# Slabs of v as 512 rows by 1024 columns, the first two brought in quarters that three token tiles follow

### What is the reference?

```python
def spatial_gate_mixer(x, w_in, ln_g, ln_b, w_s, b_s, w_out):
    z = jax.nn.gelu(x @ w_in, approximate=False)
    u, v = jnp.split(z, 2, axis=-1)                       # (B, L, SG_WIDTH) each
    v = layer_norm(v, ln_g, ln_b)
    ...
    mixed = jnp.einsum('gts,bnsgc->bntgc', ws, vp) + bias
    y = (u * mixed) @ w_out
...
    h = rms_norm(x, norm_g[i, 0])
    m, vr = spatial_gate_mixer(h, ...)
    x = x + rms_norm(m, norm_g[i, 1])
    h = rms_norm(x, norm_g[i, 2])
    x = x + rms_norm(swiglu(h, ffn_w13[i], ffn_w2[i]), norm_g[i, 3])
```

### What does the change do?

The four slabs of v become 512 rows by 1024 columns: slabs 0 and 1 hold column blocks 0 and 1, slabs 2 and 3 hold blocks 2 and 3. Slabs 0 and 1 come in quarters of two row chunks. Tiles 0, 1 and 2 take each quarter as it lands, with both column blocks open in six PSUM banks. The x loads of tiles 2, 3, 4 and 6 wait for one quarter each. ScalarE's order of squares and Gelus follows the new order of units, and VectorE's statistics (`bn`) of tiles 0 to 3, blocks 0 and 1, move from the seventh tile to the end of the stage.

```diff
-    for nb in range(4):
-        t.append(("sg_w_in", 0, 0, 8, 2048 + 512 * nb, 512))
+    for c0 in (2048, 3072):
+        for r0 in (0, 512):
+            t.append(("sg_w_in", 0, r0, 4, c0, 1024))
...
+            def v_w(nb, kc):
+
+                return slotk(2 * (nb // 2) + kc // 4)[:, kc % 4, (nb % 2) * 512:(nb % 2) * 512 + 512]
+
+            def v_unit(t, nb):
+                b = take(e, ("v", nb, t), nxt("v", SING6), [(a_gelu, ("v", nb, t))])
+                slab(2 * (nb // 2))
+                slab(2 * (nb // 2) + 1)
+                e.wait_ge(*v_ev.at((1, t)))
+                for kc in range(8):
+                    x = e.matmul(ps(b), hT[:, kc, tcols(t)], v_w(nb, kc), start=kc == 0, stop=kc == 7)
+                x.then_inc(*mm.up(("v", nb, t)))
+
+            def v_part(t, kq):
+
+                if kq % 2 == 0:
+                    e.wait_ge(*landed_quarter[kq // 2].at(kq // 2))
                 else:
+                    e.wait_ge(*landed_slab[kq // 2].at(kq // 2))
                 e.wait_ge(*v_ev.at((1, t)))
+                for nb in range(2):
+                    if kq == 0:
+                        take(e, ("v", nb, t), nxt("v", SING6), [(a_gelu, ("v", nb, t))])
+                    for kc in (2 * kq, 2 * kq + 1):
+                        x = e.matmul(ps(bank["v", nb, t]), hT[:, kc, tcols(t)], v_w(nb, kc), start=kc == 0, stop=kc == 7)
+                    if kq == 3:
+                        x.then_inc(*mm.up(("v", nb, t)))
...
             n1(0)
-            v_unit(0, 0, 0)
+            v_part(0, 0)
             n1(1)
-            v_unit(0, 0, 1)
-            v_unit(1, 0, 0)
+            v_part(1, 0)
+            v_part(0, 1)
+            v_part(1, 1)
+            v_part(0, 2)
+            v_part(1, 2)
             n1(2)
-            v_unit(1, 0, 1)
-            v_unit(2, 0)
+            v_part(2, 0)
+            v_part(2, 1)
+            v_part(2, 2)
+            v_part(0, 3)
+            v_part(1, 3)
             n1(3)
+            v_part(2, 3)
             v_unit(3, 0)
-            v_unit(0, 1)
             n1(4)
-            v_unit(1, 1)
-            v_unit(2, 1)
+            v_unit(3, 1)
             n1(5)
-            v_unit(3, 1)
             for t in range(4, 16):
                 v_unit(t, 0)
...
             for t in range(1, 16):
+                if t < 3:
+                    ev(1, t)
                 if t + 1 < 16:
                     in1(1, t + 1)
-                ev(1, t)
+                if t >= 3:
+                    ev(1, t)
                 if t + 1 < 16:
                     hb1(t + 1)
-                if t == 6:
-                    for u in range(4):
-                        bn(u, 0)
-                        bn(u, 1)
                 if t >= 6:
                     bn(t - 2, 0)
                     bn(t - 2, 1)
-            for t in (14, 15):
+            for t in (14, 15, 0, 1, 2, 3):
                 bn(t, 0)
                 bn(t, 1)
...
-                if i == 0:
-                    e.dma_start(out=dst[:, :, 0:256], in_=src[:, :, 0:256]).then_inc(*landed_half.up("half", 16))
-                    e.dma_start(out=dst[:, :, 256:512], in_=src[:, :, 256:512]).then_inc(*landed_slab[0].up(0, 16))
+                if i < 2:
+                    e.dma_start(out=dst[:, 0:2, :], in_=src[:, 0:2, :]).then_inc(*landed_quarter[i].up(i, 16))
+                    e.dma_start(out=dst[:, 2:4, :], in_=src[:, 2:4, :]).then_inc(*landed_slab[i].up(i, 16))
                     return
...
             for t in range(8):
+                if t == 2:
+                    e.wait_ge(*landed_quarter[0].at(0))
+                if t == 3:
+                    e.wait_ge(*landed_slab[0].at(0))
                 if t == 4:
-                    e.wait_ge(*landed_x[3].at((1, 3)))
+                    e.wait_ge(*landed_quarter[1].at(1))
+                if t == 6:
+                    e.wait_ge(*landed_slab[1].at(1))
                 load_x(1, t)
```

More of the change, by code:

```diff
@@ L268, in build_program @@
         landed_slab = [sig("landed_slab%d" % i) for i in range(NSLOT)]
-        landed_half = sig("landed_half")
+        landed_quarter = [sig("landed_quarter%d" % i) for i in range(2)]
         landed_rows, landed_ws, landed_bs, landed_w0 = sig("rows"), sig("ws"), sig("bs"), sig("w0")
@@ L319, in slab @@
             def slab(i):
-                if i == 0:
-                    e.wait_ge(*landed_half.at("half"))
+                if i < 2:
+                    e.wait_ge(*landed_quarter[i].at(i))
                 e.wait_ge(*landed_slab[i % NSLOT].at(i))
@@ L354, in prog_pe @@
             e.matmul(ps(b, 98), vrow[:, :], identf[0:98, 0:98], start=True, stop=True).then_inc(*mm.up("vecs"))
[L357 to L364, removed]
+            def v_w(nb, kc):
[11 more added lines that the diff above has]
+                    e.wait_ge(*landed_quarter[kq // 2].at(kq // 2))
                 else:
-                    e.wait_ge(*landed_slab[0].at(0))
+                    e.wait_ge(*landed_slab[kq // 2].at(kq // 2))
                 e.wait_ge(*v_ev.at((1, t)))
[L368 to L372, removed]
+                for nb in range(2):
[5 more added lines that the diff above has]
+                        x.then_inc(*mm.up(("v", nb, t)))
             def n1(t):
@@ L421, in prog_pe @@
                 for nb in range(4):
-                    x = e.matmul(ps(b, 512, 32, 0, 32 * nb), hT[:, kc, tcols(S)], slot(nb)[:, kc, :], start=kc == 0,
+                    x = e.matmul(ps(b, 512, 32, 0, 32 * nb), hT[:, kc, tcols(S)], v_w(nb, kc), start=kc == 0,
                                  stop=kc == 7)
@@ L959, in prog_act @@
             e.activation(out=junkq[:, 0:4], in_=w0q[:, :], func=AF.Gelu).then_inc(*a_sq.up("table"))
-            for t in range(3):
+            for t in range(5):
                 sq_in(1, t, xs0[t % 8][:, :])
-            for t in range(4):
+            for t in range(16):
                 gelu_v(t, 0)
+                if t >= 3 and t + 5 < 16:
+                    sq_in(1, t + 5, xs0[(t + 5) % 8][:, :])
+                gelu_v(t, 1)
                 if t < 3:
[L966 to L975, removed]
+                    sq_in(1, t + 5, xs0[(t + 5) % 8][:, :])
             for t in range(16):
```

### What does the profiler show before the change?

The page is one execution under the profiler, slowest core; times in us unless marked ns, Lnnn a source line. Parts: engine busy times, 40 slices in busy tenths (PEclk is TensorE's granted clock), DMA queues, the critical chain, the costliest instruction groups (busy, mean ns, idle before and its releaser), DMA issues.

```text
span 1716.6 us, 29205 instructions; the slowest of 8 cores (1709.9 to 1716.6 us)
## 1 busy us (share of the span) xinstructions
PE 1632.7 (95%) x9982; PEld 895.0 (52%) x9982; DVE 694.2 (40%) x1241; ACT 530.2 (31%) x984; POOL 238.3 (14%) x351
## 2 busy tenths in 40 slices
PE   3899999999999999999988999998999999999998
PEld 2444665544555555544435555555556555555443
DVE  2667755555222222134423566666552222222222
ACT  2433332444111111133333555555341111111111
POOL 1123100112000000111112222223310000000000
PEclk7999999999999999999989999999999999999999
DMA  8592843344622211442393133336675202201332
GB/s 191 119 132 38 155 96 50 124 141 127 105 37 38 50 18 33 65 119 102 111 162 111 63 107 114 112 100 161 128 160 84 38 1 50 50 13 54 108 110 100
DMA packets 96783, 157.75 MB, mean 92 GB/s; under 512 B 7586, under 2 KB 67268, under 8 KB 96644
## 3 DMA queue, kind: packets, MB, share of 16 engines
q0 software_dynamic: 51792, 55.94, 21.8%
q1 hardware_dynamic: 44704, 99.89, 17.8%
q10 hardware_dynamic: 148, 0.05, 0.0%
HBM read 168.09 MB, written 43.71 MB: 123 GB/s over the span
## 4 chain that ended last, share of the span: by engine, by line
PE 87%; ACT 4%; DVE 3%; issue 3%; DMA 2%; POOL 1%; ACTq 0%; DVEq 0%; POOLq 0%
PE ps L531 18%; PE ps L536 18%; PE ps L474 11%; PE ps L478 10%; PE ps L434 7%; PE ps L656 6%; PE ps L370 6%; PE ps L642 3%; DMA slot<-sg_w_in 2%; PE ps L329 1%; PE ps L582 1%; ACT hb L909 1%; DVE ps L1214 1%; PE ps L440 1%; DVE xb L1239 1%
## 5 line engine op out<-in xcount | busy, mean ns | idle before, releaser
L531 PE MATMUL ps<-hT,slot 128*128 128x512 bf16 (+2 forms) x1760 | 343.1, 338 | 1.0 <-DVE hT L1214 0.8
L536 PE MATMUL ps<-hT,slot 128*128 128x512 bf16 (+2 forms) x1760 | 343.1, 338 | 0.0
L1214 DVE TENSOR_TENSOR gh<-gh,ps 128x512 bf16<-128x512 bf16 (+2 forms) x220 | 128.5, 585 | 456.7 <-PE ps L536 449.9
L1013 ACT ACTIVATE gh<-ps 128x512 bf16<-128x512 f32 (+2 forms) x220 | 112.8, 514 | 470.3 <-PE ps L531 470.3
L536 PEld LDWEIGHTS ps<-hT,slot 128*128 128x128 bf16 x1760 | 172.1, 98 | 135.0
L531 PEld LDWEIGHTS ps<-hT,slot 128*128 128x128 bf16 x1760 | 171.5, 98 | 134.3 <-issue 1.6
L1703 POOL TENSOR_TENSOR stat<-stat,mhalf 128x1 f32<-128x1 f32 (+1 forms) x170 | 104.2, 619 | 735.2 <-DVE stat L1226 320.4
L474 PE MATMUL ps<-slotk,gh 128*128 128x512 bf16 x638 | 142.5, 379 | 0.0
L478 PE MATMUL ps<-slotk,gh 128*128 128x512 bf16 x638 | 142.4, 379 | 0.0
L370 PE MATMUL ps<-slot,hT 128*128 128x512 bf16 (+1 forms) x528 | 118.3, 383 | 22.8 <-DMA slot<-sg_w_in 20.7
L656 PE MATMUL ps<-slot,hT 128*128 128x512 bf16 x512 | 125.2, 394 | 5.8 <-DVE Sst L1498 2.1
(11 more groups left out here) (221 smaller groups left out, 1660.6 us busy)
## 6 DMA issues: line engine op xcount, KB each, us to landing
xb<-xr SPq DMA_DIRECT2D x47, 512.0 KB, 3.9
xr<-xb SPq DMA_DIRECT2D x42, 512.0 KB, 3.0
slot<-ffn_w POOLq DMA_DIRECT2D x20, 1024.0 KB, 15.6
slotk<-ffn_w POOLq DMA_DIRECT2D x10, 1024.0 KB, 10.8
Sch<-st_in SPq DMA_DIRECT2D x16, 512.0 KB, 5.8
sts<-Sch SPq DMA_DIRECT2D x16, 512.0 KB, 3.5
yp<-xb SPq DMA_DIRECT2D x16, 512.0 KB, 2.6
xb<-xp SPq DMA_DIRECT2D x15, 512.0 KB, 3.6
```

The costliest lines, as they stand in the source:

```text
L531: x = e.matmul(ps(b, n), slot(base + 2 * jj)[:, kc, fs], hT[:, kc, c0:c0 + n], start=kc == 0, stop=kc == 7)
L536: x = e.matmul(ps(b, n), slot(base + 2 * jj + 1)[:, kc, fs], hT[:, kc, c0:c0 + n], start=kc == 0, stop=kc == 7)
L1013: e.activation(out=gh[:, f, c0:c0 + n], in_=ps(bank["fa", li, f, c], n), func=AF.Silu).then_inc(*a_silu.up(("f", li, f, c)))
L1214: return e.tensor_tensor(out=out, in0=a, in1=b, op=op)
```

### How fast was the old version?

| | |
|---|---|
| Time before | 1719.25 us (1718.59 to 1721.4) |
| Profiled execution, its own time | 1718.22 us |
| Span in the trace, slowest core (core 6) | 1716.6 us |
| TensorE matmul busy | 1632.7 us, 95% of the span |
| VectorE / ScalarE / GpSimd busy | 40% / 31% / 14% |
| Chain of waits, shares of the span | PE 87%, ACT 4%, DVE 3%, issue 3%, DMA 2% |
| TensorE busy in 10 to 20, 20 to 30, 30 to 40, 40 to 50 us | 0.89, 2.72, 6.47, 5.97 us |
| Granted clock in the same four stretches | 0.65, 0.50, 0.66, 0.86 |
| DMA share in the same four stretches | 1.08, 0.97, 0.85, 0.44 |
| TensorE's waits for slabs of `sg_w_in` | 20.7 us in 3 waits, the longest 10.2 |

### What was expected?

The first 50 us were taken as bound by the DMAs of the first two slabs. The sum 11 (front) + 2.6 (statistics) - 1 (their backlog) = 12.6 us gave about 1707 us, range 1702 to 1714 us.

### Faster or slower?

Change in run time: -1.1%.

The changed kernel takes 1700.17 us (median of 4 runs, 1699.71 to 1701.96) against 1720.01 us before on the same chips (4 runs). The ratio is 0.9887, 95% interval 0.9873 to 0.9902: 19.8 us faster, where 12.6 us were forecast. The time lies under the forecast range.

The account below looks back on a forecast made before the run.

Parts of the forecast that it names:

- Time won in the first 50 us reaches the end: From slab 1's landing to the end of the stage TensorE is nearly gapless, so time won at the front should reach the end.
- Slab 1 lands near 36 us: Front of the kernel: with longer rows and x loads behind slab 1, it lands near 36 us instead of 46.7.
- the term for the x loads: Front of the kernel: loads of x6 and x7 now stand behind slab 1, estimated to bring 1 to 3 us more.
- The term for the longer rows: First two slabs: a slab of 1024 columns lands in 10.8 us, one of 512 in 15.6; 9.6 us over two.
- Behind it come 12 matmuls, then tile 3, 9 us in all: After slab 1: 12 matmuls, some 4 us at reduced clock, tile 3 and two transposes 4.8 us; four tiles at about 45 us.
- the term of the sum that was mis-sized: Four tiles have both column blocks at about 45 us instead of 56.5 us, which wins 11 us.
- The statistics give 2.6 us: Ten statistics in a row, 6.0 us, made TensorE wait 2.6 us for a scaled tile; moving them wins 2.6 us.
- Their backlog costs 1 us at the u half: Eight statistics, 5.5 us, return ahead of the layer norm of v, where VectorE idled 10.7 us; charged 1 us.

### Why was the prediction right in direction and short in size?

The forecast was 1707 us (1702 to 1714); it came to 1700.17 us, 19.8 us faster than before instead of 12.6.

The main cause of the gain is that TensorE no longer idles for the first two slabs of v: its waits for them fell from 20.7 us to 1.9 us. Two things had to come together, and each is shown. First, the weights come in time: slab 1 was whole at 25.7 us instead of 46.7, and with short rows and the old rule for the x loads (x4 goes out when x3 has landed) put back together the waits for weights were 8.5 us again and two runs took 1712.0 and 1713.3 us. Second, tiles use the quarters as they land, with both column blocks open: with the quarters landing as early but nothing multiplied before both slabs were whole, the kernel took 1709.3 us, 9.1 us more. The moved statistics are the smaller third part: put back, the kernel took 1705.5 us, 5.4 us more.

Step by step:

- "Time won in the first 50 us reaches the end": right. The first mixing matmul of the u half came 16.5 us earlier on the median core, and the whole span was 18.1 us shorter. Nothing gave it back.
- "Slab 1 lands near 36 us": wrong, 25.7 us measured, 21.0 us sooner than before where 10.7 were forecast. This is the step that failed, and in it above all the term for the x loads that now wait for a quarter to land (the gates), put at 1 to 3 us for two tiles. The gates hold back more than x6 and x7: by the traces 13 x tiles had been moved when slab 1 was whole before and 5 after, and their queue's time on the DMA engines fell from 21.6 us to 9.0 us. In time of landing the gates brought 5.3 us in the new order (with them taken out the slab packets ended at 31 us) and 10.4 us in the kernel before (36.3 us in place of 46.7). The term for the longer rows, 9.6 us, was taken from transfers elsewhere in the kernel, and was low rather than high: the rest of the 21.0 us, 15.7 or 10.6 us, came with the new slabs, though the slab queue's own time on the engines fell by 4.2 us only. SyncE's timeline of the kernel before has x8 issued at 22.9 us and more behind it, so the x loads could have been read.
- "Behind it come 12 matmuls, then tile 3, 9 us in all": wrong the other way. Slab 1 came so early that TensorE was behind it: its next product began at 27.4 us, 24 matmuls of the three tiles were left, and the four tiles were complete 13.8 us after the landing, at 39.5 us and not 45. The two errors, a landing 10.3 us too late and work behind it 4.8 us too short, cancel in part; together they are the term of the sum that was mis-sized: 11 us forecast, 17.0 us measured (56.5 to 39.5 us). That the time missed the range by only 2 us is owed to this in part.
- Not in the forecast: in the new order of work a landing ahead of 31 us was worth nothing. With the gates on the x loads taken out the slab packets ended at 31 us instead of 25.7 and the kernel took 1700.3 us; with the gates kept and rows half as long (512 columns) it took 1700.2 us. Only short rows (256 columns in the first slab, 512 in the second) together with the old x rule brought the waits back. In the kernel before, the gates alone gave 5.4 us, with a new wait of 3.6 us for VectorE in it. So neither the gates nor rows of 1024 columns are needed by themselves; in the new order of work either was enough. The gates with rows of 256 columns were not run.
- "The statistics give 2.6 us": the mechanism is right, the size low. Put back behind the seventh tile, they cost one wait of 2.4 us, 3.8 us by the start of the mixing, and 5.4 us in the time; 1.6 us of the rest came at the change to the second layer, with the clock of the last step below.
- "Their backlog costs 1 us at the u half": wrong. The wait there was 1.2 us before and after.
- About 1.6 us more (18.1 less 16.5) came from a place that the forecast didn't look at. At the change to the second layer core 0's granted clock in two 25 us windows was 0.93 and 0.86 before and 1.00 and 0.93 after, with the same waits. The stretch around it took 616.0 or 616.1 us in the three kernels that have the statistics at the seventh tile and 613.9 to 614.6 us in the five that don't. That the program runs earlier is not the reason: a kernel without the moved statistics and one with them started the mixing at 156.2 and 156.3 us, and took 616.0 and 614.6 us. The cause is open.

What stays open: how the 19.8 us divide exactly. The parts taken back one at a time (9.1, 5.4 and 12 us) add to more than the whole, so they are not independent. The last 1.7 us of the timed gain beyond the median cores' 18.1 us fit the narrower spread of the cores (the start of the mixing spread over 6.2 us before and 2.7 us after), but no run isolates that.

### What carries over to other kernels?

When a kernel starts on weights that are still landing, count all that is queued beside them up to the landing, not only what the change moves, and count in time on the DMA engines by queue. Then ask which side is last once the transfer is faster: here it was soon TensorE and the chain of x tiles, so that a landing 5 us later cost nothing. A gate that holds an activation back to let weights pass is paid for at the other end: with it TensorE waited 2.0 us for tile 2, and in the kernel before it held up VectorE by 15 us, as an eviction stood behind the gated tile. Splitting weights along the contraction with several output tiles open lets work begin on the first quarter; that was worth 9 us here, and in the new order the kernel took the same time with and without the gates.

### What did the runs show of the hardware that was not expected?

- Halving the rows of the slab transfers (packets of 1 KB in place of 2 KB, 2176 in place of 1088) cost the slab queue only 1.6 us of engine time and no time of the kernel. In 18 to 24 us, beside the same x loads, the slab queue moved 0.48 MB in 248 packets in the changed kernel and 0.49 MB in 506 packets with the halved rows; the x queue moved 0.93 MB both times. The Trainium skill, in "DMA: Bandwidth & Descriptors", section on queues, rings and completion order, says that a DMA engine takes its queues in turn, a whole packet at a time, and that one packet there can hold many descriptors. The trace agrees if two of the short pieces ride in one turn. In the kernel before, in 18 to 24 us, the slab queue moved 462 pieces (0.35 MB) and the x queue 74. No run tells whether that is the same rule: the x loads went out one every 2 us and more there, so their queue may have been short of work for part of the time.
- The granted clock mattered twice. It was 0.58 before and 0.88 after in 20 to 40 us, where TensorE was busy 9.2 and 15.5 us. In the kernel with short rows, 8 matmuls of 512 columns took 3.57 us after TensorE had idled 5.6 us (granted clock 0.50 in 33 to 36.5 us, its lower level of 1.2 GHz), and 1.89 us at 49.1 us (1.00 in 49 to 51 us, 2.4 GHz). And at the change to the second layer, 700 us behind the changed code, the windows of core 0 show 0.93 and 0.86 before and 1.00 and 0.93 after with the same waits. The second follows the place of the statistics and not the shift in time, over eight kernels, and is unexplained.
